# Freeing one place of a weight ring during linear attention, and loading the first output weights beside that stage

**Profile.** The page is one execution under the profiler, slowest core; times in us unless marked ns, Lnnn a source line. Parts: engine busy times, 40 slices in busy tenths (PEclk is TensorE's granted clock), DMA queues, the critical chain, the costliest instruction groups (busy, mean ns, idle before and its releaser), DMA issues. The chain is left out here.

```text
span 3838.8 us, 38758 instructions
## 1 busy us (share of the span) xinstructions
PE 3225.6 (84%) x10776; PEld 1809.4 (47%) x10776; DVE 2546.7 (66%) x6594; ACT 1139.0 (30%) x3683; POOL 2290.6 (60%) x2052
## 2 busy tenths in 40 slices
PE   7667799889988789988978779998997777777777
PEld 5556565436435545534535545543553543322332
DVE  3362288978884298887773288887976159854444
ACT  2221223333331233343332233334332123222222
POOL 0000077777775077777776067777777047777776
PEclk9777799999999799999999799999998789899999
DMA  4103199999999199999999289999999359999999
GB/s 156 33 1 115 62 370 411 374 364 379 355 370 340 61 355 411 409 370 373 346 356 394 72 290 410 410 370 368 378 359 344 106 185 365 363 374 397 409 409 364
DMA packets 347957, 1188.01 MB, mean 309 GB/s; under 512 B 34528, under 2 KB 75488, under 8 KB 341984
## 3 DMA queue, kind: packets, MB, share of 16 engines
q0 software_dynamic: 294912, 1073.87, 73.3%
q1 hardware_dynamic: 52832, 111.67, 8.1%
HBM read 1183.31 MB, written 2.10 MB: 309 GB/s over the span
## 5 line engine op out<-in xcount | busy, mean ns | idle before, releaser
L2082 POOL DMA_INDIRECT arena<-in_peer_u,arena x1024 | 1109.4, 1083 | 1206.9 <-DVE arena L1945 883.9
L2110 DVE SCALAR_TENSOR_TENSOR arena<-arena 128x1024 f32<-128x1024 f32 x1024 | 1252.8, 1224 | 443.4 <-DMA arena<-in_peer_u,arena 410.4
L2090 POOL DMA_INDIRECT arena<-in_peer_v,arena x1024 | 1181.0, 1153 | 324.4 <-issue 259.3
L2188 PE MATMUL ps<-arena 128*128 128x512 f32 x2048 | 1136.8, 638 | 248.2 <-ACT arena L2173 198.2
L2192 PE MATMUL ps<-arena 128*128 128x512 f32 x2048 | 1103.5, 621 | 1.8 <-DVE arena L902 1.8
L2188 PEld LDWEIGHTS ps<-arena 128*128 128x128 f32 x2048 | 370.9, 198 | 651.0 <-ACT arena L2173 331.9
L2192 PEld LDWEIGHTS ps<-arena 128*128 128x128 f32 x2048 | 393.9, 198 | 346.7 <-issue 328.6
L2173 ACT ACTIVATE arena<-arena 128x128 f32<-128x128 f32 x1024 | 387.8, 391 | 325.2 <-DVE arena L2138 249.4
L2161 ACT ACTIVATE arena<-arena 128x4 f32<-128x4 f32 x256 | 75.9, 297 | 812.8 <-DVE arena L2132 812.8
L400 PE MATMUL ps<-arena 128*128 128x256 f32 x896 | 242.4, 386 | 1.0 <-DVE arena L429 1.0
L400 PEld LDWEIGHTS ps<-arena 128*128 128x128 f32 x896 | 170.9, 193 | 130.3 <-issue 117.1
(11 more groups left out here) (351 smaller groups left out, 3564.3 us busy)
## 6 DMA issues: line engine op xcount, KB each, us to landing
arena<-in_w_in SPq DMA_DIRECT2D x36, 1024.0 KB, 7.9
arena<-in_w_out SPq DMA_DIRECT2D x16, 1024.0 KB, 15.7
arena<-in_peer_wq SPq DMA_DIRECT2D x16, 1024.0 KB, 5.2
arena<-in_peer_u,arena POOLq DMA_INDIRECT x1024, 6.5
arena<-in_peer_v,arena POOLq DMA_INDIRECT x1024, 6.5
arena<-in_w_in SPq DMA_DIRECT2D x8, 848.0 KB, 6.6
arena<-in_w_in SPq DMA_DIRECT2D x4, 1120.0 KB, 8.7
arena<-in_w_in SPq DMA_DIRECT2D x4, 1040.0 KB, 8.1
```

The source lines that it names most:

```text
L2082: pool.indirect_dma_start(u[:, g % RING_U, :], None, K.dram["peer_u"], bass.IndirectOffsetOnAxis(idx[:, (g // TILE) % 2, g % TILE:g % TILE ...
L2090: pool.indirect_dma_start(v[:, g % RING_V, :], None, K.dram["peer_v"], bass.IndirectOffsetOnAxis(idx[:, (g // TILE) % 2, g % TILE:g % TILE ...
L2110: nc.vector.scalar_tensor_tensor(u[:, s % RING_U, :], u[:, s % RING_U, :], 1.0, hb[:, (s // TILE) % 2, :], ALU.mult, ALU.mult, accum_out=d ...
L2188: nc.tensor.matmul(K.ps[:, 0, :], diag[:, g % RING_DIAG, :], v[:, g % RING_V, 0:512], start=(g % TILE == 0), stop=(g % TILE == TILE - 1), ...
```

**Starting point.**

- time, median of 3: 3828.61 us (3826.94 to 3836.83)
- profiled execution: 3840.07 us, span 3838.8 us
- granted TensorE clock, mean: 0.918 of full speed
- TensorE matmul, busy: 3225.6 us (84%)
- VectorE, busy: 2546.7 us (66%)
- ScalarE, busy: 1139.0 us (30%)
- GpSimd, busy: 2290.6 us (60%)
- DMA, mean over the span: 309 GB/s

**Computes.**

```python
for l in range(DEPTH):
    h = rms_norm(x, mix_norm[l])
    ... = jnp.split(h @ w_in[l], splits, axis=-1)
    y_a = ssd_mixer(...)
    y_b = gdn_mixer(...)
    y_c = gla_mixer(gla_q, gla_k, gla_v, gla_glr, gla_r, gla_w_gate[l], gla_b_gate[l], gla_norm[l])
    y_d = dsa_mixer(...)
    x = x + jnp.concatenate([y_a, y_b, y_c, y_d], axis=-1).astype(x.dtype) @ w_out[l]
    x = x + memory_xattn(rms_norm(x, xattn_norm[l]), rms_norm(mem, mem_norm[l]), ...)
    x = x + peer_ffn(rms_norm(x, ffn_norm[l]), peer_w_query[l], peer_sub_keys[l], peer_u[l], peer_v[l])

def gla_scan(q, k, v, gk):
    ...
        att = jnp.einsum("bhtd,bhsd,bhtsd->bhts", qc, kc, dec)
        o = jnp.einsum("bhts,bhse->bhte", att, vc) + jnp.einsum("bhtd,bhde->bhte", qc * jnp.exp(gc), s)
        s = s * jnp.exp(gc[:, :, -1, :])[..., None] + jnp.einsum(
            "bhsd,bhse->bhde", kc * jnp.exp(gc[:, :, -1:, :] - gc), vc)
```

**Change tried.** gla's buffers are laid out anew: some go to the region `ci`, the others fill one place of the ring behind `ht` and a second place, so that the place into which the first chunk of output weights will be written stays free. The load of this chunk now waits for the end of ssd, the stage before gla; the load of `mem`, in the first half of a layer, and that of the second chunk wait for gla's end as before. The arithmetic is the same.

```diff
-SHARED = {"gla end", "dsa inputs", "keys", "used", "query", "h placed", "gate", "rows", "y"}
+SHARED = {"gla end", "ssd end", "dsa inputs", "keys", "used", "query", "h placed", "gate", "rows", "y"}
...
+        v.also("ssd end")
...
+        p.also("ssd end")
...
+        a.also("ssd end")
...
-    tmp = Temps(K, AT["ht"], AT["end"])
-    gc, d, e = tmp(TH), tmp(2, TH), tmp(2, TH)
-    qm, qb, kb = tmp(H, TH), tmp(2, H, TH), tmp(2, TH)
-    acc, part, att = tmp(TH), tmp(TH), tmp(HT, H, P)
+    tmp = Temps(K, AT["ht"], AT["ring"] + SLOT)
+    qm, qb, att = tmp(H, TH), tmp(2, H, TH), tmp(HT, H, P)
+    tmp = Temps(K, AT["ci"], AT["att"])
+    gc, d, e, kb, acc, part = tmp(TH), tmp(2, TH), tmp(2, TH), tmp(2, TH), tmp(TH), tmp(TH)
+    glast, sc, ssq, rinv, nw = tmp(HT), tmp(HT), tmp(8), tmp(8), tmp(8)
+    early = CHUNK_AT[S.phase, "out", 0] % NSLOT
+    assert early in (1, 2)
+    tmp = Temps(K, AT["ring"] + (3 - early) * SLOT, AT["ring"] + (4 - early) * SLOT)
     qg, kdt, kdf = tmp(TH), tmp(HT, P), tmp(TH)
-    glast, sc, ssq, rinv, nw = tmp(HT), tmp(HT), tmp(8), tmp(8), tmp(8)
     stt, h1, gate = tmp(HT, 256), tmp(256), tmp(HT, 256)
...
         if kind == "out" and n == 0:
+            for e in ENGINES:
+                yield M.issued(e, "ssd end", f)
+                sp.wait_ge(M.done[e], M.mark(e, "ssd end", f))
+        if kind == "out" and n == 1:
             for e in ENGINES:
                 yield M.issued(e, "gla end", f)
                 sp.wait_ge(M.done[e], M.mark(e, "gla end", f))
```

**Outcome.** Run time stayed within half a per cent, down by 0.49%.

| | before | after |
|---|---|---|
| time, median | 3833.33 us (3824.61 to 3841.22) | 3811.4 us (3805.76 to 3824.35) |
| ratio after to before | | 0.9951, 95% interval 0.9935 to 0.9967 |
| span of the profiled execution | 3838.8 us | 3814.7 us |
| TensorE's waits for output weights, four phases | 37.6 us | 7.4 us |

The kernel became faster by 0.49% (0.33 to 0.65%), some 19 us; the medians lie 21.9 us apart. In both traces the compute instructions and gathers stand in the same order on every engine. So what differs is the place of gla's buffers and the moment of four loads; in the first half of a layer the load of `mem`, which stood ahead of that of the first output weights before, now stands behind it.

What follows compares the result with a forecast made beforehand. TensorE's waits for output weights after gla, 37.6 us over four phases, were taken as the bound, on the critical path in the last. 4.5 + 7.4 + 10 = 22 us, trimmed to 18, gave 3811 us, range 3796 to 3829.

Steps and rivals of the forecast that it cites:

- First phase, 4.5 us expected: Start of the output projection, first phase: loads land in 5.5 to 12.5 us, so all 4.5 us of TensorE's wait should be won.
- Last phase, 7.4 us expected: Join of gla and output projection, last phase: of TensorE's 11.9 us wait, 7.4 us gained, one chunk's matmuls.
- the second load would take the first one's place in the queue: Last phase's output weights: landing 14.65 us after issue, the second load is wanted 4.5 us too early.
- Middle phases, half of 6.3 and 14.9 us expected: Second and third phase, beside the expert gathers: about half of both waits won, 10 us together; the gathers' rate takes part.
- The pause of the gathers between two phases: Joins where experts wait for the mixer and DMA engines are nearly idle: a shorter mixer should shorten them; no separate size.
- the 4 us that were taken off the sum for further waits: Whole kernel: the summed gain of 22 us was trimmed to 18 for further waits.
- The strongest way to a slower kernel: New interleaving puts projection ahead of expert matmuls; gathers stall 10 us or more in each later phase: 3841 us; slower 0.07.

**Why the prediction was right, and where its terms were off.**

The prediction said 3811 us, by waits of TensorE for output weights that would go; measured were 3811.4 us, a ratio of 0.9951 (0.9935 to 0.9967). The main cause is shown: the first chunk of output weights is in SBUF when the projection begins, in the first and the last phase above all; TensorE's waits for output weights fell from 37.6 to 7.4 us. With gla's buffers moved but the load late the kernel took 1.0008 (0.999 to 1.0026) of the time before; with the load early in the first and last phase alone 0.9961 (0.9945 to 0.9977); in the second and third alone 0.9992 (0.9979 to 1.0006). The mechanism held and the gain was of the size forecast, but two terms of the sum were off, and that they nearly cancelled is luck.

- *First phase, 4.5 us expected, the wait alone.* It gave 6.6 us, from 176.0 to 169.4 us between gla's end and the first gather. The wait of 4.5 us is 3.7 us of it, as 0.8 us of another kind is left. Most of the rest is TensorE's clock: after its idle time the first chunk took 9.7 us at a mean granted clock of 0.72, where the first chunk after the change took 7.0 us at 1.00. With TensorE kept busy by extra matmuls during the wait, the first chunk took 6.9 us, so the idle time cost 2.7 us beyond itself; the prediction had no term for that. The Trainium skill, "TensorE: Matmul & The Clock Gate", section "HAM oscillation — how this bites in real kernels", describes a wait for a DMA between groups of matmuls after which the next group starts at the lower clock; the trace agrees, with 9.7 against 7.0 us.
- *Last phase, 7.4 us expected.* The step that the second load would take the first one's place in the queue and be 4.5 us late held: it landed 14.78 us after its issue, against 14.65 us for the first load before, and TensorE waited 3.9 us for it. (The loads' own rows give 4.4 us for the delay, not 4.5.) From gla's end to the end of the projection's matmuls the phase went from 44.3 to 37.3 us, 7.0 us less. The clock gave nothing here: the first chunk took 8.6 us before, and now the second, behind the wait of 3.9 us, takes 8.4 us, where the others take 6.9 to 7.2 us.
- *Middle phases, half of 6.3 and 14.9 us expected, 10 us together.* This term was mis-sized: with the load early in these two phases alone the kernel gained 0.08% (-0.06 to 0.21%), about 3 us, at most 8. In the second phase 159.5 us between gla's end and the first gather became 153.1 us, all of its wait and not half; whether all of these 6.4 us reach the end the runs do not show, as their interval holds both 6 and 0 us. In the third the wait of 14.9 us went and the phase lasted as long as before, from first gather to first gather 880.3 and 880.2 us. The pause of the gathers between two phases, which was to shorten, went from 130.2 to 123.6 us at the end of the second and from 124.8 to 128.6 us at the end of the third. "Half" was a guess; the share is not a constant but depends on what stands behind the wait.

That 3811 and 3811.4 lie so close is luck in part. The middle term was about 7 us too large, the first 2.1 us too small, and the 4 us that were taken off the sum for further waits came from no row. The forecast also started at 3828.6 us, where the kernel before took 3833.3 us beside the kernel after: 18 us were forecast, and 19 (by the ratio) to 22 us (by the medians) measured.

Why the wait in the third phase was worth nothing is seen from where the gathers stop. The last gather beside the third and beside the fourth phase, before (start, length):

```profile
2101.25 0.94 POOL L2090 DMA_INDIRECT arena<-in_peer_v,arena  x1 [0.31 <-issue]
...
2970.10 0.94 POOL L2090 DMA_INDIRECT arena<-in_peer_v,arena  x1 [0.30 <-issue]
```

In the fourth phase they end before the projection's matmuls start (2978.9), and in the first there are none, so TensorE's wait sets the end. In the second they end inside the projection (at 1216.5, within 1199.2 to 1238.9). In the third they run until after the projection's matmuls have ended (2095.8), and the experts' instructions stand between those of the projection.

Where the third phase lost the time is read from the trace after. The start of the projection's matmuls moved from 677.0 to 663.9 us after the phase's first gather, 13.1 us earlier, and their end from 749.1 to 739.7 us, 9.4 us earlier. VectorE's timeline there (start, length, what, idle time before and its cause):

```profile
2066.94 1.22 DVE L2120 SCALAR_TENSOR_TENSOR arena<-arena 128x1024 f32<-128x1024 f32 x1 [1.32 <-DMA arena<-in_peer_u,arena]
...
2069.50 1.22 DVE L2120 SCALAR_TENSOR_TENSOR arena<-arena 128x1024 f32<-128x1024 f32 x1 [1.25 <-DMA arena<-in_peer_u,arena]
...
2070.72 0.68 DVE L1584 TENSOR_TENSOR arena<-arena,ps 128x512 f32<-128x512 f32 x1
```

The projection's matmuls end at 2066.53, but the last addition to the residual (L1584) stands on VectorE behind expert instructions (L2120) that wait for gathered rows, and runs at 2070.72, 4.2 us later. TensorE's timeline behind it, and the windows of its transposes and of the memory's keys:

```profile
2071.55 1.10 PE L2202 MATMUL ps<-arena 128*128 128x512 f32 x2 [2.13 <-DVE arena L1584]
2076.40 3.68 PE L365 MATMUL ps<-arena 128*128 128x128 f32 x16 [3.76 <-DVE arena L334]
...
2074.00:2081.00 7.00, 3.68 (x16) 0.52 1.04 395
2081.00:2097.40 16.40, 16.21 (x68) 0.89 0.63 239
```

and the same two stretches before:

```profile
2100.88 1.97 PE L365 MATMUL ps<-arena 128*128 128x128 f32 x16 [1.65 <-DVE arena L334]
...
2098.00:2104.20 6.20, 3.20 (x19) 1.00 1.03 397
2104.20:2119.00 14.80, 14.54 (x68) 1.00 0.75 280
```

TensorE now idles twice ahead of the norm's transposes, for 2.13 and 3.76 us, where it idled 1.65 us before. Its clock is granted at 0.52 there instead of 1.00, the transposes take 3.68 instead of 1.97 us, and the memory's keys 16.2 instead of 14.5 us. It is not one trace's chance: with the load early in the second and third phase alone the transposes took 3.68 us too, and in all four traces with the load late in the third phase, with one idle stretch of 1.65 to 3.51 us ahead of them, 1.97 us. At the end of the keys, 1.7 us of the 9.4 us are left (770.1 us after the first gather, before 771.8), less than the traces differ by: 770.1 and 773.2 us in the two with the load early in the third phase, 771.1 to 772.9 us in the four with it late. The whole third phase lasts 880.2 to 880.9 us in all six. So the time won was given back to the rate of the gathers, by VectorE's fixed order, and to TensorE's clock.

The strongest way to a slower kernel, that the program's interleaving would be laid out anew and hold the gathers up, did not come: the compute instructions and gathers stand in the same order on every engine in both traces. The range of 3796 to 3829 us held.

**What to carry to other kernels.**

A wait for a load is worth its time only in the stretches where the waiting engine sets the end; beside a stream that another resource paces, in one fixed order with it, a wait of 15 us can be worth nothing (here beside the gathers in the third phase). So look first where that stream ends, ahead of the wait or behind it, and measure the stretch from an event before the wait to the next event that starts new work (here from gla's end to the first gather), in both kernels: it is steadier than the whole time, whose runs spread by 17 us (in the first phase it is 176.0 to 176.3 us in the four traces with the load late there). And when one load of a run of them is moved ahead, the next becomes the one that is waited for (here 3.9 us of the last phase's 11.9 us came back, and the slow chunk behind the wait with them).

**What the runs showed of the hardware that was not expected.**

- Idle time of TensorE of 4.5 us ahead of a chunk of 1 MB cost 2.7 us more in the chunk, which ran in part at the lower clock of 1.2 GHz (mean granted clock 0.72); with TensorE busy in between the cost was gone. In the third phase the clock worked against the change: two new idle stretches of 2.1 and 3.8 us, with two matmul records between them, and behind them a granted clock of 0.52 where it was 1.00. One idle stretch of 3.5 us there, with the load late, left it at 1.00.
- After the change, the three loads of output weights that wait for gla's end, of 1 MB each, landed 5.1 to 10.0 us after their issue in the first phase, with no gathers beside them, and 20.7 to 32.5 us in the third, beside gathers. The loads beside the gathers therefore have to start that much earlier.
